# New places for the norm chains of a two-layer decoder trunk, and statistics by eight matmuls in its last group

### What does this kernel compute?

```python
def rms_norm(x, g):
    y = x * lax.rsqrt(jnp.mean(x * x, axis=-1, keepdims=True) + RMS_EPS)
    return y * g

def trunk_layer(x, c, ...):
    sh1, sc1, ga1, sh2, sc2, ga2 = split(silu(c) @ w_ada + b_ada)
    h = rms_norm(x, g_pre1) * (1 + sc1) + sh1
    b_g, c_g, xc, q, k, v, gates = split(h @ w_in)
    y_conv = short_conv(c_g * xc) gated by b_g, @ w_br_conv
    y_attn = window_attention(q, k, v) @ w_br_attn
    g_conv, g_attn = split(sigmoid(gates))
    mixed = (g_conv * y_conv + g_attn * y_attn) @ w_o
    x = x + ga1 * rms_norm(mixed, g_post1)
    h2 = rms_norm(x, g_pre2) * (1 + sc2) + sh2
    ff = square(relu(h2 @ w_ff1)) @ w_ff2
    return x + ga2 * rms_norm(ff, g_post2)
```

### What was edited?

- The places of the chains change: `AT_FF1` takes its statistics one block later, `AT_GATE` has its residuals, statistics and normed chunks earlier, and the two blocks of a tile with a short side get tables of their own (`AT_FF1_SHORT`, `AT_GATE_SHORT`).
- `pre2` of the last two tiles (4 and 5) has no sums on VectorE any more; eight matmuls take its statistics. Its squares go as bf16 into `big[:, 24..31]`.
- The halo's squares become a step of their own (`h_sq`), ahead of its statistics; the halo's steps stand earlier, and its load waits for weight slice 13 instead of 15.

```diff
@@ -167,7 +167,8 @@
             out.append((at["res"][c // 2], ("sq", pre) + nxt + (c - 2,)))
     if nxt:
         out.append((at["sq"], ("sq", pre) + nxt + (6,)))
-        out += [(at["sum"][i], ("sum", pre) + nxt + (i,)) for i in range(3)]
+        if summed_first(pre, nxt[0]):
+            out += [(at["sum"][i], ("sum", pre) + nxt + (i,)) for i in range(3)]
         out.append((at["pre"], ("rms", pre) + nxt))
         for c in range(0, NCH, 2):
             out.append((at["nrm"][c // 2], ("nrm", pre) + nxt + (c,)))
@@ -176,13 +177,19 @@
 
 def summed_first(which, t):
 
-    return which in ("pre1", "pre2") or (which == "post1" and TL[t].side == 0)
+    if which == "pre2":
+
+        return t < NTILE - 2
+    return which == "pre1" or (which == "post1" and TL[t].side == 0)
 
 
 AT_WO = {"rms": 1, "res": (3, 5, 7, 9), "sq": 11, "sum": (12, 12, 13), "pre": 15, "nrm": (16, 16, 17, 18)}
-AT_FF1 = {"rms": 1, "res": (3, 4, 6, 8), "sq": 9, "sum": (7, 9, 10), "pre": 13, "nrm": (13, 14, 15, 17)}
+AT_FF1 = {"rms": 1, "res": (3, 4, 6, 8), "sq": 9, "sum": (7, 9, 10), "pre": 14, "nrm": (14, 15, 16, 17)}
 AT_FF2 = {"rms": 1, "res": (1, 3, 5, 7), "sq": 7, "sum": (5, 7, 9), "pre": 11, "nrm": (11, 11, 13, 13)}
-AT_GATE = {"rms": 1, "res": (3, 5, 6, 8), "sq": 9, "sum": (7, 9, 10), "pre": 13, "nrm": (13, 13, 15, 16)}
+AT_GATE = {"rms": 1, "res": (3, 4, 5, 6), "sq": 7, "sum": (6, 8, 9), "pre": 11, "nrm": (11, 11, 13, 14)}
+
+AT_FF1_SHORT = {"rms": 1, "res": (4, 6, 8, 10), "sq": 12, "sum": (10, 12, 13), "pre": 17, "nrm": (17, 17, 17, 18)}
+AT_GATE_SHORT = {"rms": 1, "res": (3, 4, 6, 7), "sq": 9, "sum": (7, 9, 11), "pre": 15, "nrm": (15, 15, 16, 17)}
 
 
 def woven(units, extras):
@@ -315,9 +322,9 @@
                 plan += woven(q_k_v(b), [])
                 p = dense_block(a, l, gates(4, 6)) + dense_block(b, l, gates(0, 6), 2)
                 p += dense_block(a, l, gates(6, 12), 8) + dense_block(b, l, gates(6, 12), 14)
-                plan += woven(p, [(5, ("diag", group, l)), (9, ("h_norm",)), (11, ("h_aff",)), (15, ("h_kv",))])
+                plan += woven(p, [(3, ("diag", group, l)), (4, ("h_sq",)), (6, ("h_norm",)), (7, ("h_aff",)), (10, ("h_kv",))])
             else:
-                plan += woven(q_k_v(a) + dense_block(a, l, gates(0, 12), 8), norm_chain(2 * last[0] + 1, last[1], "post2", AT_GATE))
+                plan += woven(q_k_v(a) + dense_block(a, l, gates(0, 12), 8), norm_chain(2 * last[0] + 1, last[1], "post2", AT_GATE_SHORT if TL[a].lo(l) else AT_GATE))
                 plan += woven(q_k_v(b) + dense_block(b, l, gates(0, 12), 8), [(7, ("diag", group, l))])
             plan += mods(1)
 
@@ -345,7 +352,7 @@
             plan += mods(4)
 
             for t in (a, b):
-                plan += woven(head_block(t, l, ff1[:20]), norm_chain(b, l, "post1", AT_FF1) if t == a else [])
+                plan += woven(head_block(t, l, ff1[:20]), norm_chain(b, l, "post1", AT_FF1_SHORT if TL[a].lo(l) else AT_FF1) if t == a else [])
             plan += mods(5)
             for t in (a, b):
                 plan += woven(dense_block(t, l, ff1[20:]) + ff2_block(t, l, range(2), 12), [])
@@ -564,6 +571,8 @@
         s = TL[t].side
         if which == "post1":
             return big[s][:, 16 + m, :]
+        if which == "pre2":
+            return big[s][:, 24 + m, :]
         return sqr[s][:, m % 2, :]
 
     def squares(which, t, p):
@@ -938,6 +947,9 @@
                 stat(*s[1:])
             elif s[0] == "rms" and summed_first(s[1], s[2]):
                 stat_of_sums(*s[1:])
+            elif s[0] == "rms" and s[1] == "pre2":
+                for m in range(NCH):
+                    stat(*s[1:], m)
             elif s[0] == "conv":
                 conv(*s[1:])
             elif s[0] == "sc":
@@ -965,7 +977,8 @@
 
             lo = lo_of(which, t, l)
             wait_x(act, which, t, l, c + 1)
-            a_sq.done(e.activation(out=squares(which, t, c // 2)[:, :, lo:T], in_=x_of(which, t, l)[:, c:c + 2, lo:T], func=AF.Square),
+            room = squares(which, t, c // 2) if summed_first(which, t) else big[TL[t].side][:, 24 + c:26 + c, :]
+            a_sq.done(e.activation(out=room[:, :, lo:T], in_=x_of(which, t, l)[:, c:c + 2, lo:T], func=AF.Square),
                       (which, t, l, c), (which, t, l, c + 1))
 
         def rms(which, t, l):
@@ -1062,8 +1075,6 @@
             a_att.done(e.activation(out=rv, in_=rv, func=AF.Exp, scale=-1.0), ("rD", t, l, n))
 
         def halo_norm():
-            act.wait_ge(xh_here, "xh")
-            a_sq.done(e.activation(out=sqh, in_=xh, func=AF.Square), ("h",))
             act.wait_ge(ps_full, "h_stats")
             a_norm.done(e.activation(out=rstdh, in_=bank(BANK_O)[:, 0:128], func=AF.Ln, bias=epsc[:, 0:1]), ("h_ln",))
             act.wait_ge(a_norm, "h_ln")
@@ -1109,6 +1120,9 @@
                 inverse(*s[1:])
             elif s[0] == "h_norm":
                 halo_norm()
+            elif s[0] == "h_sq":
+                act.wait_ge(xh_here, "xh")
+                a_sq.done(e.activation(out=sqh, in_=xh, func=AF.Square), ("h",))
             elif s[0] == "h_aff":
                 halo_affine()
             elif s[0] == "h_u":
@@ -1476,7 +1490,7 @@
         sp.wait_ge(w_here[8], 8)
         for half in range(2):
             load(x_here[1][half], xT[1], 1, half)
-        sp.wait_ge(w_here[15 % NWSLOT], 15)
+        sp.wait_ge(w_here[13 % NWSLOT], 13)
         xh_here.done(e.dma_start(out=xh, in_=xh_d), ("xh",))
 
         for s in PLAN:
```

### What did one profiled run look like?

How to read it: one execution, slowest core, us unless ns; L and a number is a source line. 1 busy time by engine, 2 the same in 40 slices (tenths; PEclk the granted TensorE clock), 3 DMA queues, 4 the chain that set the end, 5 groups by cost and what they waited for, 6 DMA issues and landing times.

```text
span 2450.2 us, 44972 instructions; the slowest of 8 cores (2438.8 to 2450.2 us)
## 1 busy us (share of the span) xinstructions
PE 2367.1 (97%) x16660; PEld 1433.2 (58%) x16660; DVE 1106.7 (45%) x2073; ACT 998.8 (41%) x1817; POOL 246.7 (10%) x470
## 2 busy tenths in 40 slices
PE   5899999999999999999999999999998999999998
PEld 4555556665667655556665555665565666555566
DVE  2256551345661446572145664053657206465612
ACT  2444442244452445453244453244535324444422
POOL 1100111111011000011010000100000101001000
PEclk9999999999999999999999999999999999999999
DMA  9686888988568865377656465776544655645462
GB/s 185 102 130 101 124 134 148 157 140 144 107 107 137 184 130 95 59 129 118 101 94 110 72 129 103 121 172 117 100 73 84 115 101 91 109 70 97 75 119 61
DMA packets 77249, 278.43 MB, mean 114 GB/s; under 512 B 8752, under 2 KB 11952, under 8 KB 76976
## 3 DMA queue, kind: packets, MB, share of 16 engines
q0 software_dynamic: 67104, 244.35, 60.8%
q1 hardware_dynamic: 9936, 31.21, 3.9%
HBM read 509.60 MB, written 14.17 MB: 214 GB/s over the span
## 4 chain that ended last, share of the span: by engine, by line
PE 84%; DVE 7%; DMA 5%; issue 3%; ACT 2%; DVEq 0%; POOL 0%; ACTq 0%; POOLq 0%
PE pall L608 84%; DMA wslot<-w_in 3%; DVE big L1127 2%; DMA wslot<-w_ff 2%; DVE hu L1127 2%; DVE att L1127 1%; DVE hu L1161 1%; DVE xT L1127 0%; ACT L977 0%; ACT big L1041 0%; ACT L1039 0%; ACT rstd L977 0%; ACT big L968 0%; DVEq L96 0%; ACT rstd L979 0%
## 5 line engine op out<-in xcount | busy, mean ns | idle before, releaser
L608 PE MATMUL pall<-hu,wslot 128*128 128x384 bf16 (+2 forms) x7776 | 1287.9, 323 | 31.8 <-DMA wslot<-w_in 12.6
L608 PEld LDWEIGHTS pall<-hu,wslot 128*128 128x128 bf16 x7776 | 752.0, 98 | 523.0 <-issue 74.5
L608 PE MATMUL pall<-big,wslot 128*128 128x384 bf16 (+3 forms) x5640 | 895.1, 314 | 3.0 <-DVE big L1127 2.4
L608 PEld LDWEIGHTS pall<-big,wslot 128*128 128x128 bf16 x5640 | 534.0, 98 | 322.0 <-issue 9.1
L1127 DVE TENSOR_TENSOR big<-big 128x384 bf16<-128x384 bf16 (+3 forms) x571 | 247.8, 445 | 411.5 <-ACT big L1041 302.1
L1041 ACT ACTIVATE big<-pall 128x384 bf16<-128x384 f32 (+1 forms) x384 | 177.2, 481 | 244.8 <-PE pall L608 242.7
L1127 DVE TENSOR_TENSOR att<-att,Etab 128x1024 bf16<-128x1024 f32 (+1 forms) x144 | 171.5, 1193 | 121.5 <-ACT att L1055 121.5
L1055 ACT ACTIVATE att<-pall 128x1024 f32<-128x1024 f32 x140 | 143.1, 1022 | 137.6 <-DVE att L1127 72.5
L1127 DVE TENSOR_TENSOR big<-pall,big 128x384 bf16<-128x384 f32 (+1 forms) x288 | 154.0, 542 | 99.3 <-PE pall L608 71.6
L1127 DVE TENSOR_TENSOR hu<-hu,rstd 128x768 f32<-128x768 f32 (+2 forms) x100 | 89.8, 898 | 234.0 <-ACT rstd L979 232.8
L1455 POOL DMA_DIRECT2D wslot<-w_ff x192 | 101.4, 529 | 842.2 <-PE pall L608 841.8
(11 more groups left out here) (97 smaller groups left out, 1026.5 us busy)
## 6 DMA issues: line engine op xcount, KB each, us to landing
wslot<-w_ff POOLq DMA_DIRECT2D x192, 512.0 KB, 10.6
wslot<-w_in POOLq DMA_DIRECT2D x150, 512.0 KB, 10.5
wslot<-w_ada POOLq DMA_DIRECT2D x48, 512.0 KB, 12.3
wslot<-w_brc POOLq DMA_DIRECT2D x24, 512.0 KB, 7.5
wslot<-w_bra POOLq DMA_DIRECT2D x24, 512.0 KB, 6.2
wslot<-w_o POOLq DMA_DIRECT2D x24, 512.0 KB, 6.6
xT<-xin SPq DMA_DIRECT2D x12, 768.0 KB, 11.3
yout<-xT SPq DMA_DIRECT2D x20, 384.0 KB, 12.6
```

The source lines that it names most:

```text
L608: return pe.e.matmul(out, lhsT=lhsT, rhs=rhs, start=start, stop=stop, **kw)
```

### How fast was the old version?

| what | before |
| --- | --- |
| time, median of 3 runs | 2450.25 us (lowest 2449.53) |
| time of the profiled execution | 2451.71 us |
| its span, slowest core (8 cores: 2438.8 to 2450.2) | 2450.2 us |
| TensorE busy | 2367.1 us, 97% |
| VectorE busy | 1106.7 us, 45% |
| ScalarE busy | 998.8 us, 41% |
| granted TensorE clock, mean of each core | 0.994 to 0.996 |
| DMA | 278.43 MB, mean 114 GB/s |
| chain that ended last | PE 84%, DVE 7%, DMA 5%, issue 3%, ACT 2% |

### What was expected?

TensorE was taken to bound the kernel, its idle time being what can be won. Gains of 23.5 us less 3.8 us for added matmuls made about 20 us, taken as 14 us: 2436 us, range 2423 to 2449 us.

### Did it help?

About level: a run takes 0.45% less time than it did.

The changed kernel takes 2438.61 us (median of 8 runs, lowest 2437.64) against 2449.91 us before (8 runs, lowest 2448.60): a ratio of 0.9955, 95% interval 0.9944 to 0.9966. It is about 11 us faster. The times of kernels are medians of all their runs; in some runs of most kernels the cores of a die worked at a lower clock and took 2490 us or more, and the ratios are taken from the other runs. The profiled execution took 2438.04 us, its slowest core 2436.5 us (all cores 2429.1 to 2436.5).

A forecast was written before the change was run, and what follows sets the result against it.

The forecast's parts named there:

- the ceiling that was named: TensorE's idle time ahead of matmuls waiting for VectorE's norm steps, 42.3 us, plus 1.7 us for the halo's chain.
- The halo's stall, 1.5 us: First group's halo: its earlier steps were to save 1.5 us of TensorE's wait for the halo's chain.
- the weight stream may not come sooner: Reservation on the sum: weight slices, already waited for 12.6 us, may arrive no earlier, so part of the gain is lost.
- The short ff1 block, 4 us: First group's second layer: the later statistics let about four short blocks run first, credited with 4 us.
- the largest single wait of 5.5 us: TensorE's longest wait, expected in the first group's second layer, short ff1 block, ending at 704.71 us.
- One block later in the five full ff1 chains: Full ff1 chains: statistics moved one block later were to give about 1 us in each of five, 5 us.
- The earlier q-k-v chains: Chains in the q-k-v blocks: earlier places were to win about 5 us of the 17.1 us waited for normed activations.
- The last group's eight matmuls: Last group: dropping VectorE's sums wins 2 us in each of four chains, 8 us, against 3.8 us for 24 more matmuls.
- A chain whose end holds TensorE up only shifts its wait: Norm chains: where the end, not the statistics, is late, the wait passes to the next block and gain is lost.
- Slower through moved steps ahead of evictions: ScalarE and VectorE queues: steps ahead of PSUM evictions cost TensorE 1.5 us in some twelve chains, giving about 2472 us.
- the 6 us taken off the sum for loss: Whole kernel: about 20 us summed, cut to 14 us for waits that only shift and weights that come no sooner.

### Why was the prediction right in its total, and which of its terms were not?

The forecast was 2436 us (2423 to 2449); 2438.61 us came, 11.3 us less than before instead of 14. That TensorE is the bound and that its idle time is what can be won held in the main. But the ceiling that was named, 44 us of waits for norm steps and for the halo's chain, left out two things from which time came: waits for weight slices, and the clock that falls behind waits. The terms behind the sum were mostly off, in both directions.

The main cause. Two parts that add up make the gain. The larger is that of the norm chains: their new places with the eight matmuls, but with the halo as before, gave a ratio of 0.9970 (0.9958 to 0.9982), some 7 us. The halo's part, with the norm chains as before, gave 0.9983 (0.9973 to 0.9993), some 4 us; together the change gave 0.9955. Of the norms' part 2.1 us stand in the second group's full ff1 blocks, 2.4 us in the last group's q-k-v blocks and 1.4 us in the short ff1 block. The halo's part works through a weight slot: GpSimd stood idle for 26.08 us until the halo's key and value matmuls had read their weights for the last time, and now for 19.95 us, and TensorE's waits for the slices behind it, 3.1 us as the mean of the cores between 80 and 160 us, are zero on all of them. With those matmuls alone put back late, TensorE waited 2.8 us for slices again as the mean of the cores.

- *The halo's stall, 1.5 us, and "the weight stream may not come sooner".* This step failed, though the change gained more than it said. In the changed kernel the stall was not saved, it moved: 1.68 us ahead of the statistics became 2.04 us ahead of the key and value matmuls. What was gained, 4.3 us in that stretch as the mean of the cores, came mostly with the stream: its next slices were issued at 103.3 instead of 109.3 us, and 3.1 us of waits went. 0.9 us of it is the clock: less of the stretch was worked at 0.50. The prediction did not ask which read frees a slot. The one wait was traded for the other: with the key and value matmuls put back alone the stall was gone, the waits for slices were back, and the stretch was about 1.1 us longer than in the changed kernel, with half of the time at 0.50 taken off in both.
- *The short ff1 block, 4 us, as the largest single wait of 5.5 us.* The row was misread. The 5.5 us wait lies at the start of the program, ahead of the first statistics at 35.9 us, and is still there. The wait in the short block was 4.26 us, and the later place turned it into five waits that sum to 4.11 us. The stretch still became 1.4 us shorter, because after one wait of 4.26 us TensorE worked at 0.50 (1.2 GHz) for 2.8 us and after the short ones it did not. With the old place put back alone the stretch took 91.61 us instead of 89.74, and both the single wait and the lower clock were there again. That the block gained at all by the later place was forecast, but not by this mechanism.
- *One block later in the five full ff1 chains, about 1 us each.* Right for the second group's two, 2.1 us together, where a wait of 0.68 us ahead of the statistics went away; the first group's 0.4 us is not clear of the scatter of the cores. In the last group it was wrong in sign: with the later place but the sums kept, the two stretches were 0.3 and 0.4 us longer than before, as the wait only passed to the normed chunks. That is some 2 us for 5.
- *The earlier q-k-v chains, about 5 us.* Mis-sized. They gave 2.4 us in the last group, whose waits of 0.43 and 1.12 us for normed chunks went, cost 1.4 us in the second group, where the statistics now come 0.53 us before their sums are there, and about nothing in the short block: 1.2 us net. One table serves chains of two lengths.
- *The last group's eight matmuls, 8 - 3.8 = 4.2 us.* Mis-sized: with the sums put back alone the two layers took 0.45 and 0.91 us more, so they bring 1.4 us. They pay in tile 4's chain alone, where a wait of 2.14 us ahead of the statistics went. In tile 5's the later place had already done that, and eight matmuls for two cost about 1 us.
- *A chain whose end holds TensorE up only shifts its wait.* This reservation was right, in the short ff1 block and in the last group; the total for waits on normed activations rose from 17.1 to 18.5 us.
- *Slower through moved steps ahead of evictions, 2472 us.* No stretch shows it; in the second group's q-k-v blocks, the one row of the table that became longer, the wait that came in was for a sum.

That the total came out near is in part luck. The halo's term was about 3 us too low; the short block (2.6 us), the full ff1 chains (some 3 us), the q-k-v chains (3.8 us) and the eight matmuls (2.8 us) were together some 12 us too high; and the 6 us taken off the sum for loss, for the right reason but without a working, covered most of the difference.

### What carries over to other kernels?

Where weights stream in order through a ring of slots, look for the last reader of each slot: one small matmul that reads late holds back every slice behind it, and the view of GpSimd's issues shows it as one long idle time ended by TensorE. An earlier read can stall in its turn, as the halo's did for 2.04 us; a place in between, which might spare both waits, was not tried. When a chain is serial, moving its first wait can just move the wait; ask when the last link is ready, and give chains of different length places of their own. When two changes meet in one chain, as the later place and the eight matmuls in tile 5's, take each away alone before the gain is put down to one. Read TensorE's waits one by one with their times before a total or a longest is put down to a block, and compare stretches on cores whose granted clock was the same in them.

### What did the runs show of the hardware?

One long wait cost more than several short ones of the same sum: after 4.26 us without work the granted clock was 0.50 (1.2 GHz) for the next 2.8 us, and after five waits of at most 1.44 us each, 4.11 us in all, it stayed at 1.00. So part of the price of a wait stands in the busy time of the work behind it, where the view of waits does not show it; with less time at 0.50, TensorE's busy time did not grow with 24 more matmuls. Shorter waits were followed by 0.50 on some cores and not on others: after the halo's stall of 2.04 us, at 102.2 us, on one of eight in the changed kernel. Nor does 0.50 need a wait: on core 3 of the changed kernel it stood from 148.20 to 151.60 us, behind 128 matmuls of two columns each (143.81 to 147.16 us) and no wait.

The price of a lower clock can be read from equal cores. In the changed kernel the halo's stretch took 185.97 to 185.98 us on five cores and 187.60 to 187.66 us on the three that had 3.4 us at 0.50 in it (core 3: 148.20 to 151.60 us), 1.7 us more. The Trainium skill, page "TensorE: Matmul & The Clock Gate", section "Terms", prices time at a reduced clock at that time multiplied by one minus the granted share; 3.4 us at 0.50 make 1.7 us by it, and the trace agrees. Where a wait stood behind the slow work, 3.4 us at 0.50 cost much less: in the last group's first layer before, from post1's statistics to post2's first, it fell on six cores, which took 108.31 to 108.81 us, and the two without it took 108.29 and 108.32 us.

On one chip the granted clock was 0.81 in stretches of up to 15.1 us, at the same moments on neighbouring cores, while TensorE was busy throughout, for instance near 840 us, and the kernel before took 2456.35 us there instead of 2449.2 to 2449.9 us. What brings it about was not tried.
